# Attention values by probabilities in three 16-bit passes, twelve units of fourteen, with two tiles between turn and product

## The chip, the cores and the metric

One Trainium2 chip, one of its cores. The metric is the device time of the whole program in microseconds, the median of several runs. Engines: TensorE (PE: matmuls, its weight loads are PEld), VectorE (DVE), ScalarE (ACT), GpSimd (POOL) and SyncE (SP, which issues the DMAs).

## The reference

A float32 model on 256 tokens of width 1024, in two blocks, two layers each:

```python
for l in range(2):                                   # first block
    x = x + 0.5 * swiglu(rms_norm(x), ...)           # stages F0, F2
    x = x + hybrid_mixer(rms_norm(x), ...)           # stages A0, A1: gmlp branch and an 8-head attention over the top 64 keys
    x = x + 0.5 * swiglu(rms_norm(x), ...)           # stages F1, F3
for l in range(2):                                   # second block, stages B0, B1
    h = rmsnorm(x); c = split_columns(h @ w_in)
    # four branches of 4 heads x 64: y_a, y_b (latent), y_c (compressed + selected "s" + window "w"), y_d (stick-breaking)
    p = masked_softmax(q k^T * scale + bias);  y = p @ v
    merged = sum_i sigmoid(h @ w_merge[i]) * (y_i @ w_branch[i]);  x = x + merged @ w_out
```

## The kernel before

Tokens lie along the free dimension, features along the 128 partitions. Weights stream through a ring of six chunks of 128 x 2048 float32; GpSimd splits each chunk in two halves into a 16-bit high part (the upper half of the float32, read in place) and a 16-bit low part, and the activations are stored as such pairs too. A product of weights and activations is then three 16-bit passes: high by high, high by low, low by high. A **tile** of work on TensorE (`gemm(kind, n)`) is eight steps of these three passes, 24 matmuls of 256 columns. A `merge(br, n)` is such a tile and two steps more (`prod`), 30 matmuls. A tile's PSUM bank is taken from a table by its place in `TILES_A` or `TILES_B`; in a B stage `gemm` number i waits until the result of tile i-4 has been taken out of that bank (`taken`).

Every engine's program is written out by hand in one order; semaphores tie them together.

Attention is done in **units** of four heads. A stage A0 or A1 has units 0 and 1, a stage B0 or B1 has a, s, w, b and, in another form, d: fourteen in all. A unit goes in these steps, with tiles between them so that TensorE is not idle:

- `scores(s, u)` on TensorE, in banks 4 to 7;
- scaling, mask and row maxima on VectorE (`shifts`, `shifts_a`, `biggest`), `exps` on ScalarE, `normalise` on VectorE, which writes `probs`;
- `turn(s, u)` on TensorE: twelve transposes of `probs`, into the same banks;
- `copy_turned(s, u)` on ScalarE: the turned probabilities, 128 x 1536, to SBUF (`probsT`, float32);
- `mix(s, u)` on TensorE: values by probabilities, eight float32 matmuls with 64 weight columns, even heads into partitions 0 to 63, odd heads into 64 to 127 (`mix_values`). In the trace each float32 matmul is two records;
- gating and splitting of the result (`y_parts`), after which `y_low` lets the next scores start.

In stage A, unit 1, VectorE also has the layer norm of `va`, whose standard deviation comes from ScalarE. ScalarE's order there is `copy_turned(s, 1)`, then the square root (`deviation`), then the next tiles; VectorE's is `normalise(s, 1)`, wait for `deviation`, then for each half t of the tokens a scaling and two vector products (L1778, L1780, L1781 of the profile). In stage B, `blocks()` is VectorE's taking of tile `cmp 0` (L1847).

Of the kernel before, what the change touches and what calls it, by code (L numbers as in the profile page):

```python
# [7 lines left out]
ALU = mybir.AluOpType  # L8
# [6 lines left out]
P = 128  # L15
# [36 lines left out]
def weight_pieces():  # L52
# [5 lines left out]
    for s in STAGES:  # L58
# [15 lines left out]
        elif s in MIX_B:  # L74
# [6 lines left out]
            out += plain("ag", 2) + plain("cmp", 1) + plain("cg", 2) + plain("bg", 2) + plain("dq", 2)  # L81
            out += [((s, "mla", 0), 1, 2 * 4 * P + 512, "split", (s, "bq", 3))]
            out += plain("dk", 2)
# [49 lines left out]
def tile_order():  # L133

    out = []
    for s in STAGES:
# [9 lines left out]
        elif s in MIX_B:  # L146
# [22 lines left out]
PAIR_B = {8 * br + n: 2 * ((n + 1) % 2) if br < 3 else 4 + 2 * (n % 2) for br in range(4) for n in range(8)}  # L169
GATES_B = [(kind, n) for kind in ("ag", "cg", "bg", "dg") for n in range(2)]  # L170
# [90 lines left out]
def build(nc, x_in, w_in, par_in, gm_in, grow_in, const_in, out):  # L261
    ctx = ExitStack()
    with ctx:
# [41 lines left out]

        def const(name, h=None):
# [16 lines left out]
        probs, e = area(0, 4, PACK)  # L323
        probsT, e = area(e, 4, PACK)
# [5 lines left out]
        rot, e = area(e, 13, T)  # L330
        v_tok, e = area(e, TT, 512)
        va_tok, e = area(e, TT, 512)
# [18 lines left out]
        d_qkT, e = area(e, 4, T)  # L351
        a_v, e = area(e, TT, BW)
        b_v, e = area(e, TT, BW)
        d_v, e = area(e, TT, BW)
        c_vg, e = area(e, TT, P)
        c_g, e = area(e, TT, 12)
# [104 lines left out]
        turned_copied = signal("turned_copied", units)  # L461
        mixed = signal("mixed", units)
# [82 lines left out]
        with nc.Block() as block:  # L545
# [49 lines left out]
            def _(pe):  # L595
# [215 lines left out]
                def mix(s, u, v):  # L811
                    pe.wait_ge(*turned_copied.at((s, u)))
                    mix_values(v).then_inc(mixed.by((s, u)), 1)

                def mixer_a(s):
# [30 lines left out]
                    def values(u):  # L846
                        mix(s, u, lambda t, h: v_tok[:, t, (4 * u + h) * HD:(4 * u + h + 1) * HD])
# [49 lines left out]
                def mixer_b(s):  # L897
# [108 lines left out]
                    gemm("ag", 1)  # L1006
                    mix(s, "a", lambda t, h: a_v[:, t, h * HD:h * HD + HD])
                    gemm("cmp", 0)
# [6 lines left out]
                    mix(s, "s", lambda t, h: c_vg[:, t, 0:HD])  # L1015
# [10 lines left out]
                    mix(s, "w", lambda t, h: c_vg[:, t, HD:P])  # L1026
                    gemm("dg", 1)
# [7 lines left out]
                    mix(s, "b", lambda t, h: b_v[:, t, h * HD:h * HD + HD])  # L1035
                    merge(0, 5)
# [32 lines left out]
                    for n in range(2, 8):  # L1069
                        merge(1, n)  # L1070
# [1170 lines left out]
```

## Time and profile before

| | |
|---|---|
| median of three runs | 1537.79 us (1537.47 to 1537.88) |
| profiled execution, its own time | 1536.93 us |
| its span | 1535.0 us |
| TensorE busy | 1520.4 us, 99% of the span |
| VectorE, ScalarE, GpSimd busy | 605.2, 475.9, 1024.3 us |
| chain that ended last | PE 97%, DVE 2% |
| mean granted TensorE clock | 0.999 |

The span is one execution as the hardware profiler saw it; its own time is 1.9 us more, and 0.86 us below the median. Matmul durations overlap each other, since matmuls are pipelined: what a matmul costs is the distance to the next one's start, not its duration.

### The profile page before, as it was taken

Reading aid. Unit: us, or ns where it says so; the run is one execution under the profiler, and the core shown is the slowest. Engines: PE = TensorE matmul, PEld = TensorE weight load, DVE = VectorE, ACT = ScalarE, POOL = GpSimd, SP = SyncE. Lnnn points to the kernel's source line nnn. Section 1 sums busy time; section 2 is a strip of 40 time slices with the busy share of each in tenths; the row PEclk is TensorE's granted clock in tenths of the full one; section 3 lists DMA queues with packets and bytes.
Section 4 is the critical chain, followed back from the end, with each engine's and each line's share of the span. In section 5 each row is a group of like instructions: output and inputs, shape, how many; then the busy total and the mean of one; then the engine's idle time right before and its main releaser. Section 6 shows DMA issues by size and latency. Waiting matters only on the chain.

```text
span 1535.0 us, 32326 instructions
## 1 busy us (share of the span) xinstructions
PE 1520.4 (99%) x13737; PEld 1182.3 (77%) x13739; DVE 605.2 (39%) x1473; ACT 475.9 (31%) x1245; POOL 1024.3 (67%) x557
## 2 busy tenths in 40 slices
PE   8999999999999999999999999999999999999998
PEld 6666788888666866669889966668888889888885
DVE  3332275335332333315834533224444434353432
ACT  3321163413231133204541332213443313343322
POOL 6977576566777677775666677774658665648663
PEclk9999999999999999999999999999999999999999
DMA  9656544546565565565445465554455564446451
GB/s 384 218 193 205 191 172 166 188 167 220 200 212 193 193 228 211 194 205 190 169 165 192 166 234 203 209 192 154 158 197 179 178 206 154 172 147 241 165 192 56
DMA packets 42624, 293.95 MB, mean 191 GB/s; under 512 B 4720, under 2 KB 5232, under 8 KB 8688
## 3 DMA queue, kind: packets, MB, share of 16 engines
q1 hardware_dynamic: 41616, 290.57, 53.9%
q8 instruction: 109, 1.79, 0.4%
q10 hardware_dynamic: 864, 1.30, 0.2%
q14 instruction: 35, 0.29, 0.1%
HBM read 290.81 MB, written 1.05 MB: 190 GB/s over the span
## 4 chain that ended last, share of the span: by engine, by line
PE 97%; DVE 2%; DMA 0%; issue 0%; ACT 0%; ACTq 0%; DVEq 0%
PE ps L720 25%; PE ps L614 15%; PE ps L615 15%; PE ps L616 15%; PE ps L721 13%; PE ps L633 2%; PE ps L635 2%; PE ps L634 2%; PE ps L800 1%; PE ps L806 1%; PE ps L792 1%; DVE ps L1538 1%; PE ps L790 0%; DVE hP L1543 0%; DMA xT<-in_x 0%; PE ps L764 0%
## 5 line engine op out<-in xcount | busy, mean ns | idle before, releaser
L584 POOL TENSOR_TENSOR w_low<-ring 128x1024 f16<-128x1024 f32 (+1 forms) x548 | 1018.8, 1885 | 487.2 <-DMA ring<-in_w 486.9
L614 PE MATMUL ps<-hP,ring 128*128 128x256 f16 (+1 forms) x1952 | 473.1, 257 | 0.2 <-DVE hP L1543 0.2
L615 PE MATMUL ps<-hP,ring 128*128 128x256 f16 (+1 forms) x1952 | 472.9, 257 | 0.0
L616 PE MATMUL ps<-hP,w_low 128*128 128x256 f16 (+1 forms) x1952 | 472.8, 257 | 0.0
L720 PE MATMUL ps<-hP,ring 128*128 128x512 f16 x1280 | 416.2, 379 | 0.0
L721 PE MATMUL ps<-hP,w_low 128*128 128x256 f16 x1280 | 348.9, 273 | 0.0
L720 PEld LDWEIGHTS ps<-hP,ring 128*128 128x128 bf16 x1280 | 125.2, 98 | 150.8
L614 PEld LDWEIGHTS ps<-hP,ring 128*128 128x128 bf16 x1952 | 191.7, 98 | 23.5 <-issue 6.5
L616 PEld LDWEIGHTS ps<-hP,w_low 128*128 128x128 f16 x1952 | 190.9, 98 | 15.6
L615 PEld LDWEIGHTS ps<-hP,ring 128*128 128x128 bf16 x1952 | 191.0, 98 | 15.3
L720 PE MATMUL ps<-work,ring 128*128 128x512 f16 x528 | 171.8, 379 | 0.0
L1595 DVE TENSOR_TENSOR ps<-work,ps 128x256 f32<-128x256 f32 x160 | 68.8, 430 | 239.3 <-ACT work L1194 239.3
L615 PE MATMUL ps<-work,ring 128*128 128x128 f16 (+1 forms) x704 | 149.1, 241 | 0.0
L614 PE MATMUL ps<-work,ring 128*128 128x128 f16 (+1 forms) x704 | 148.9, 241 | 0.0
L616 PE MATMUL ps<-work,w_low 128*128 128x128 f16 (+1 forms) x704 | 148.6, 240 | 0.0
L721 PE MATMUL ps<-work,w_low 128*128 128x256 f16 x528 | 143.9, 273 | 0.0
L721 PEld LDWEIGHTS ps<-hP,w_low 128*128 128x128 f16 x1280 | 125.2, 98 | 14.2
L1194 ACT ACTIVATE work<-ps 128x256 f32<-128x256 f32 x160 | 61.4, 384 | 175.7 <-PE ps L721 175.7
L720 PEld LDWEIGHTS ps<-work,ring 128*128 128x128 bf16 x528 | 51.7, 98 | 62.4
L614 PEld LDWEIGHTS ps<-work,ring 128*128 128x128 bf16 x704 | 69.2, 98 | 3.9
L1387 ACT ACTIVATE work<-ps,half_bias 128x256 f32<-128x256 f32 x64 | 30.3, 476 | 134.6 <-PE ps L616 134.6
L616 PEld LDWEIGHTS ps<-work,w_low 128*128 128x128 f16 x704 | 69.0, 98 | 3.3
(271 smaller groups left out, 1714.0 us busy)
## 6 DMA issues: line engine op xcount, KB each, us to landing
ring<-in_w SPq DMA_DIRECT2D x261, 1024.0 KB, 4.8
ring<-in_w SPq DMA_DIRECT2D x12, 512.0 KB, 3.7
con<-in_const SPq DMA_DIRECT2D x1, 2812.0 KB, 18.1
gm<-in_gm SPq DMA_DIRECT2D x2, 1024.0 KB, 17.2
ring<-in_w SPq DMA_DIRECT2D x2, 768.0 KB, 4.4
ring<-in_w SPq DMA_DIRECT2D x2, 560.0 KB, 4.7
ring<-in_w SPq DMA_DIRECT2D x2, 544.0 KB, 3.7
xT<-in_x SPq DMA_DIRECT2D x2, 256.0 KB, 4.3
```

The costliest lines, as they stand in the source:

```text
L584: nc.gpsimd.tensor_tensor(w_low[:, c % SLOTS, a:b], ring[:, c % SLOTS, a:b], w_high[:, c % SLOTS, a:b], ALU.subtract).then_inc(split.by((c ...
L614: nc.tensor.matmul(bank, w_high[:, slot, a:a + m], rhs(k, 0), start=(k == 0), stop=False)
L615: nc.tensor.matmul(bank, w_high[:, slot, a:a + m], rhs(k, 1), start=False, stop=False)
L616: mm = nc.tensor.matmul(bank, w_low[:, slot, a:a + m], rhs(k, 0), start=False, stop=(k == kt - 1))
L633: nc.tensor.matmul(bank, at_rest(0), w_high[:, slot, a:a + n], start=(k == 0), stop=False)
L634: nc.tensor.matmul(bank, at_rest(0), w_low[:, slot, a:a + n], start=False, stop=False)
L635: mm = nc.tensor.matmul(bank, at_rest(1), w_high[:, slot, a:a + n], start=False, stop=(k == DK - 1))
L720: nc.tensor.matmul(ps[:, b, :], w_high[:, slot, a:a + P], both.rearrange("p s t -> p (s t)"), start=(k == 0), stop=False)
L721: mm = nc.tensor.matmul(ps[:, b, 0:T], w_low[:, slot, a:a + P], both[:, 0, :], start=False, stop=(k == kt - 1))
L1194: nc.scalar.activation(rest[:, j % 2, i, :], ps[:, 2 * (j % 4) + i, T:2 * T], ACT.Copy).then_inc(rest_out.by((s, j, i)), 1)
L1387: nc.scalar.activation(sig2[:, p % 4, :], ps[:, b, 0:T], ACT.Tanh, scale=0.5, bias=half_bias[:, at:at + 1]).then_inc(merge_tanh.by((s, br, ...
L1595: nc.vector.tensor_tensor(both, rest[:, j % 2, i, :], both, ALU.add).then_inc(rest_in.by((s, j, i)), 1)
```

## The change

The values by probabilities product of the twelve softmax units is done in three 16-bit passes. `copy_turned` now writes the 16-bit high part, a new VectorE instruction `low_turned` writes the low part (turned probabilities in PSUM less the high part, 128 x 1536), a new GpSimd instruction `split_values` writes the values' low part once for each value tensor, and `mix` has 24 matmuls instead of 8. Between `turn` and `mix` there is one more tile in each unit; that tile is taken from the stretch before or behind, and all later tiles and merges of a B stage move up by one. Unit d stays as it was.

```diff
+                def split_values(s, kind):
+                    v, high, low = {"v": (v_tok, v_tok_h, v_tok_l), "av": (a_v, a_v_h, a_v_l), "cvg": (c_vg, c_vg_h, c_vg_l),
+                                    "bv": (b_v, b_v_h, b_v_l)}[kind]
+                    pool.wait_ge(*taken(s, (kind, 3 if kind == "v" else 1)))
+                    nc.gpsimd.tensor_tensor(low, v, high, ALU.subtract).then_inc(v_split.by((s, kind)), 1)
                 for c in range(NCHUNK):
+                    for s, kind, piece in VALUES:
+                        if c == PLACE[s, piece, 1 if kind == "v" else 0][0][0] + 3:
+                            split_values(s, kind)
...
-                def mix(s, u, v):
-                    pe.wait_ge(*turned_copied.at((s, u)))
-                    mix_values(v).then_inc(mixed.by((s, u)), 1)
+                def mix(s, u, v_of, high, low):
+                    pe.wait_ge(*v_split.at((s, v_of)))
+                    pe.wait_ge(*turned_low.at((s, u)))
+                    for h in range(0, 4, 2):
+                        for t, (out, tok) in enumerate(((slice(0, T), slice(0, T)), (slice(P, T), slice(T, PACK)))):
+                            for i, (v, part) in enumerate(((high, 0), (high, 1), (low, 0))):
+                                for g in (h, h + 1):
+                                    o = HD * (g % 2)
+                                    mm = nc.tensor.matmul(ps[o:o + HD, 4 + h // 2, out], v(t, g), probsTP[:, g, part, tok],
+                                                          start=(t == 0 and i == 0), stop=(t == 1 and i == 2))
+                    mm.then_inc(mixed.by((s, u)), 1)
...
# TensorE, stage A
                     turn(s, 0)
-                    gemm("va", 1)
+                    gemm("va", 1), gemm("va", 2)
                     values(0)
-                    gemm("va", 2)
+                    gemm("va", 3)
                     pe.wait_ge(*y_low.at((s, 0)))
                     unit(1)
-                    gemm("va", 3)
                     for n in range(5):
                         gemm("ga", n)
                     turn(s, 1)
-                    gemm("ga", 5)
+                    gemm("ga", 5), gemm("ga", 6)
                     values(1)
-                    gemm("ga", 6), gemm("ga", 7), gemm("gb", 0), gemm("gb", 1)
+                    gemm("ga", 7), gemm("gb", 0), gemm("gb", 1)
# TensorE, stage B
                     turn(s, "a")
-                    gemm("ag", 1)
-                    mix(s, "a", ...)
-                    gemm("cmp", 0)
+                    gemm("ag", 1), gemm("cmp", 0)
+                    mix(s, "a", "av", ...)
+                    gemm("cg", 0)
                     pe.wait_ge(*y_low.at((s, "a")))
                     scores(s, "s", ...)
-                    gemm("cg", 0), gemm("cg", 1), gemm("bg", 0), gemm("bg", 1), gemm("dq", 0)
+                    gemm("cg", 1), gemm("bg", 0), gemm("bg", 1), gemm("dq", 0)
                     turn(s, "s")
-                    gemm("dq", 1)
+                    gemm("dq", 1), gemm("dk", 0)
                     mix(s, "s", ...)
...
                     scores(s, "w", ...)
-                    gemm("dk", 0), gemm("dk", 1), gemm("dv", 0), gemm("dv", 1), gemm("dg", 0)
+                    gemm("dk", 1), gemm("dv", 0), gemm("dv", 1), gemm("dg", 0)
                     turn(s, "w")
-                    gemm("hid", 0), gemm("hid", 1)
+                    gemm("hid", 0), gemm("hid", 1), gemm("dg", 1)
                     mix(s, "w", ...)
-                    gemm("dg", 1)
+                    gemm("kcmp", 0), gemm("vcmp", 0)
+                    merge(0, 0)
                     scores(s, "b", ...)
-                    gemm("kcmp", 0), gemm("vcmp", 0)
-                    merge(0, 0), merge(0, 1), merge(0, 2), merge(0, 3)
+                    merge(0, 1), merge(0, 2), merge(0, 3)
                     turn(s, "b")
-                    merge(0, 4)
-                    mix(s, "b", ...)
-                    merge(0, 5)
+                    merge(0, 4), merge(0, 5)
+                    mix(s, "b", "bv", ...)
+                    merge(0, 6)
...
# ScalarE
-                    nc.scalar.activation(probsT[:, :, :], ps[:, 4:8, 0:PACK], ACT.Copy).then_inc(turned_copied.by((s, u)), 1)
+                    nc.scalar.activation(probsTP[:, :, 0, :], ps[:, 4:8, 0:PACK], ACT.Copy).then_inc(turned_copied.by((s, u)), 1)
                     take("kcmp", 0)
-                    merge(0, 0)
+                    merge(0, 0), merge(0, 1)
                     exps(s, "b")
...
# VectorE
+                def low_turned(s, u):
+                    dve.wait_ge(*turned_copied.at((s, u)))
+                    nc.vector.tensor_tensor(probsTP[:, :, 1, :], ps[:, 4:8, 0:PACK], probsTP[:, :, 0, :], ALU.subtract
+                                            ).then_inc(turned_low.by((s, u)), 1)
                         nc.vector.tensor_tensor(v, v, gmlp("ln_b"), ALU.add).then_inc(v_normed.by((s, t)), 1)
                         if t == 0:
-                            y_parts(1)
+                            low_turned(s, 1)
+                    y_parts(1)
```

The first place is VectorE's order in a stage A, unit 1, before: `normalise(s, 1)`, the layer norm's first half, `y_parts(1)`, its second half.

```order
L1689 RECIPROCAL work<-work 128x8 [waits exps_ready]
L1696 TENSOR_TENSOR work<-ps,work 128x4x128 [waits dve_chain]
L1696 TENSOR_TENSOR work<-ps,work 128x4x256
L1775 RECIPROCAL work<-work 128x2 [waits deviation]
L1778 TENSOR_SCALAR work<-work 128x512 [waits dve_chain]
L1780 TENSOR_TENSOR work<-work,gm 128x512 [waits dve_chain]
L1781 TENSOR_TENSOR work<-work,gm 128x512 [waits dve_chain]
L1741 TENSOR_TENSOR work<-ps,work 128x2x256 [waits y_high]
L1778 TENSOR_SCALAR work<-work 128x512
```

The same place in the change; L1738 is `low_turned(s, 1)`.

```order
L1726 RECIPROCAL work<-work 128x8 [waits exps_ready]
L1733 TENSOR_TENSOR work<-ps,work 128x4x128 [waits dve_chain]
L1733 TENSOR_TENSOR work<-ps,work 128x4x256
L1818 RECIPROCAL work<-work 128x2 [waits deviation]
L1821 TENSOR_SCALAR work<-work 128x512 [waits dve_chain]
L1823 TENSOR_TENSOR work<-work,gm 128x512 [waits dve_chain]
L1824 TENSOR_TENSOR work<-work,gm 128x512 [waits dve_chain]
L1738 TENSOR_TENSOR work<-ps,work 128x4x384 [waits turned_copied]
L1821 TENSOR_SCALAR work<-work 128x512
```

The new subtraction, for which `mix` waits, stands behind the wait for `deviation` and the three instructions of the layer norm's first half; `y_parts(1)` has moved behind the second half.

The second place is TensorE in the same unit: the product itself, before (sizes are out partitions x columns).

```order
L806 MATMUL ps<-work 64x256 [waits turned_copied]
L807 MATMUL ps<-work 64x128
L806 MATMUL ps<-work 64x256
L807 MATMUL ps<-work 64x128
L806 MATMUL ps<-work 64x256
L807 MATMUL ps<-work 64x128
L806 MATMUL ps<-work 64x256
L807 MATMUL ps<-work 64x128
L614 MATMUL ps<-hP,ring 128x256 [waits split,taken_act]
```

And in the change.

```order
L845 MATMUL ps<-work 64x256 [waits turned_low,v_split]
L845 MATMUL ps<-work 64x256 x5
L845 MATMUL ps<-work 64x128 x6
L845 MATMUL ps<-work 64x256 x6
L845 MATMUL ps<-work 64x128 x6
L639 MATMUL ps<-hP,ring 128x256 [waits split,taken_act]
```

Eight float32 matmuls have become 24 of 16 bits, and the first waits for VectorE and GpSimd instead of ScalarE.

## Rows read from the trace of the kernel before

**Rows 1.** Waits of TensorE, the longest of five: waiting line, releaser, total, times, longest
```profile
PE ps L682 <- DVE work L1560: 2.8, 1, 2.8
```

**Rows 2.** Timeline of TensorE around mix of A0 unit 1: start, length, engine, line
```profile
283.73 0.27 PE L616 MATMUL ps<-hP,w_low 128*128 128x256 f16 x1
283.93 0.66 PE L806 MATMUL ps<-work 128*64 128x256 f32 x4
...
285.06 0.44 PE L807 MATMUL ps<-work 128*64 128x128 f32 x4
285.44 0.28 PE L614 MATMUL ps<-hP,ring 128*128 128x256 f16 x1
```

**Rows 3.** Timeline of TensorE, B0: two 16-bit matmuls of 128 columns
```profile
1211.93 0.22 PE L1079 MATMUL ps<-work,ones 128*128 128x128 f16 x1
1211.98 0.22 PE L1080 MATMUL ps<-work,ones 128*128 128x128 f16 x1
```

**Rows 4.** Timeline of TensorE, B0: first matmul after scores s, and turn s
```profile
1101.31 0.28 PE L614 MATMUL ps<-hP,ring 128*128 128x256 f16 x1
...
1114.42 0.38 PE L800 MATMUL ps<-con,work 128*128 128x128 f32 x2
```

**Rows 5.** Groups by line and form, weight loads: count, busy us, mean ns
```profile
L908 PEld LDWEIGHTS ps<-work,w_low 128*64 128x64 f16 x8 | 0.9, 112 | 0.0
```

**Rows 6.** Groups of VectorE by form, the low part of unit d
```profile
L1998 DVE TENSOR_TENSOR work<-ps,work 128x1536 f16<-128x1536 f32 x2 | 3.5, 1758 | 0.9 <-ACT work L1444 0.9
```

**Rows 7.** Timeline of ScalarE, A0 unit 1
```profile
281.42 1.45 ACT L1222 ACTIVATE work<-ps 128x1536 f32<-128x1536 f32 x1 [0.83 <-PE ps L800]
...
284.18 0.29 ACT L1296 ACTIVATE work<-work,eps 128x2 f32<-128x2 f32 x1
```

**Rows 8.** Timeline of VectorE, A0 unit 1
```profile
284.71 1.57 DVE L1778 TENSOR_SCALAR work<-work 128x512 f32<-128x512 f32 x1
...
287.05 0.69 DVE L1781 TENSOR_TENSOR work<-work,gm 128x512 f32<-128x512 f32 x1
...
288.26 0.54 DVE L1778 TENSOR_SCALAR work<-work 128x512 f32<-128x512 f32 x1
```

**Rows 9.** Timeline of ScalarE, A1 unit 1
```profile
797.57 1.45 ACT L1222 ACTIVATE work<-ps 128x1536 f32<-128x1536 f32 x1 [0.83 <-PE ps L800]
```

**Rows 10.** Timeline of VectorE, A1 unit 1
```profile
800.87 1.77 DVE L1778 TENSOR_SCALAR work<-work 128x512 f32<-128x512 f32 x1
...
803.39 0.69 DVE L1781 TENSOR_TENSOR work<-work,gm 128x512 f32<-128x512 f32 x1
```

**Rows 11.** Timeline of VectorE, B0 unit s
```profile
1105.29 1.93 DVE L1847 TENSOR_TENSOR work<-ps,par 64x120 f32<-64x120 f32 x8
...
1110.58 1.82 DVE L1696 TENSOR_TENSOR work<-ps,work 128x512 f32<-128x512 f32 x2
```

**Rows 12.** Timeline of TensorE, B0: turn w, then kcmp, merge(0, 0) and turn b
```profile
1139.92 0.38 PE L800 MATMUL ps<-con,work 128*128 128x128 f32 x2
...
1150.50 0.29 PE L961 MATMUL ps<-work,ring 128*128 128x15 f32 x2
...
1150.93 0.28 PE L614 MATMUL ps<-hP,ring 128*128 128x256 f16 x1
...
1164.06 0.49 PE L800 MATMUL ps<-con,work 128*128 128x128 f32 x3
```

**Rows 13.** Timeline of VectorE, B0: the end of normalise, units w and b
```profile
1135.38 1.82 DVE L1696 TENSOR_TENSOR work<-ps,work 128x512 f32<-128x512 f32 x2
...
1159.16 1.82 DVE L1696 TENSOR_TENSOR work<-ps,work 128x512 f32<-128x512 f32 x2
```

**Rows 14.** Timeline of ScalarE, B0: before the exponentials of unit b
```profile
1153.77 0.47 ACT L1387 ACTIVATE work<-ps,half_bias 128x256 f32<-128x256 f32 x1 [2.67 <-PE ps L616]
```

**Rows 15.** Timeline of GpSimd, A0 unit 1
```profile
282.26 3.75 POOL L584 TENSOR_TENSOR w_low<-ring 128x1024 f16<-128x1024 f32 x2 [1.45 <-DMA ring<-in_w]
```

**Rows 16.** Windows: length, busy (count) of PE, PEld, DVE, ACT, POOL, granted clock, DMA
```profile
11.50:15.00 3.50, 3.50 (x19) 2.60 (x18) 1.61 (x5) 1.01 (x3) 3.50 (x4) 0.51 1.08 453
```

More of the change, by code:

```diff
@@ L304, in pairs, with value_parts @@
             return work[:, at:at + n * T].bitcast(F16).rearrange("p (n s t) -> p n s t", n=n, s=2), at + n * T
+        def value_parts(at, n, low_at):
+            high = work[:, at:at + TT * n].bitcast(BF16).rearrange("p (t n two) -> p t n two", t=TT, two=2)[:, :, :, 1]
+            return high, work[:, low_at:low_at + n].bitcast(F16).rearrange("p (t n) -> p t n", t=TT), low_at + n
         def const(name, h=None):
@@ L323, in build @@
         probs, e = area(0, 4, PACK)
+        probsTP = work[:, e:e + 4 * PACK].bitcast(F16).rearrange("p (h s n) -> p h s n", h=4, s=2)
         probsT, e = area(e, 4, PACK)
@@ L351, in build @@
         d_qkT, e = area(e, 4, T)
+        v_at = e
         a_v, e = area(e, TT, BW)
@@ L461, in build @@
         turned_copied = signal("turned_copied", units)
+        turned_low = signal("turned_low", units)
+        v_split = signal("v_split", [(s, u) for s in mixers for u in (("v",) if s in MIX_A else ("av", "cvg", "bv"))])
         mixed = signal("mixed", units)
@@ L1044, in mixer_b @@
                     mm.then_inc(cmp_scores.by(s), 1)
-                    merge(0, 6), merge(0, 7)
+                    merge(0, 7), merge(1, 0)
                     pe.wait_ge(*cmp_probs.at(s))
@@ L1052, in mixer_b @@
                     mm.then_inc(cmp_turned.by(s), 1)
-                    merge(1, 0)
+                    merge(1, 1)
                     pe.wait_ge(*cmp_copied.at(s))
@@ L1059, in mixer_b @@
                     mm.then_inc(cmp_mixed.by(s), 1)
-                    merge(1, 1)
+                    merge(1, 2)
                     pe.wait_ge(*y_low.at((s, "c")))
@@ L1068, in mixer_b @@
                     mm.then_inc(stick_scores.by(s), 1)
-                    for n in range(2, 8):
+                    for n in range(3, 8):
                         merge(1, n)
+                    merge(2, 0)
                     pe.wait_ge(*stick_low.at(s))
@@ L1081, in mixer_b @@
                     mm.then_inc(stick_sums.by(s), 1)
-                    merge(2, 0), merge(2, 1), merge(2, 2)
+                    merge(2, 1), merge(2, 2), merge(2, 3)
                     pe.wait_ge(*stick_probs.at(s))
                     mix_values(lambda t, h: d_v[:, t, h * HD:h * HD + HD]).then_inc(stick_mixed.by(s), 1)
-                    for p in range(19, 32):
+                    for p in range(20, 32):
                         if s == LAST_STAGE and p == 22:
@@ L1410, in mixer_b @@
                     take("dq", 1)
+                    take("dk", 0)
                     take("bv", 0), take("bv", 1)
@@ L1413, in mixer_b @@
                         swap("bq", n)
-                    take("dk", 0)
                     exps(s, "w")
@@ L1440, in mixer_b @@
                     nc.scalar.activation(ps[:, 4:8, 0:PACK], ps[:, 4:8, 0:PACK], ACT.Ln, bias=1.0).then_inc(stick_ln.by(s), 1)
-                    for p in range(11, 17):
-                        if p == 14:
+                    for p in range(12, 18):
+                        if p == 15:
                             act.wait_ge(*stick_sp.at(s))
@@ L1447, in mixer_b @@
                     nc.scalar.activation(probsT, ps[:, 4:8, 0:PACK], ACT.Exp).then_inc(stick_probs.by(s), 1)
-                    merge(2, 1), merge(2, 2)
+                    merge(2, 2), merge(2, 3)
                     y_parts(3)
-                    for p in range(19, 24):
+                    for p in range(20, 24):
                         if s == LAST_STAGE and p == 22:
@@ L1763, in mixer_a @@
                     normalise(s, 0)
+                    low_turned(s, 0)
                     y_parts(0)
@@ L1917, in mixer_b @@
                     chain.link(nc.vector.tensor_scalar(c_g, c_g, 1.0, 0.5, ALU.add, ALU.mult))
-                    gate("ag", 0), gate("ag", 1)
+                    gate("ag", 0)
+                    low_turned(s, "a")
+                    gate("ag", 1)
                     dve.wait_ge(*mixed.at((s, "a")))
@@ L1929, in mixer_b @@
                     nc.vector.tensor_tensor(blkP[:, :, 1, :], blk, blkP[:, :, 0, :], ALU.subtract).then_inc(blk_low.by(s), 1)
+                    low_turned(s, "s")
                     dve.wait_ge(*mixed.at((s, "s")))
@@ L1942, in mixer_b @@
                     gate("dg", 0)
+                    low_turned(s, "w")
+                    gate("dg", 1)
                     dve.wait_ge(*mixed.at((s, "w")))
@@ L1962, in mixer_b @@
                     y_parts(1)
-                    merge(0, 5)
+                    merge(0, 6)
                     cp, al = cmp_p.rearrange("p (h n) -> p h n", h=4), const("alibi_cmp", 4)
@@ L1987, in mixer_b @@
                     y_parts(2)
-                    merge(1, 1)
+                    merge(1, 2)
                     dve.wait_ge(*stick_scores.at(s))
@@ L1995, in mixer_b @@
                                                    ).then_inc(stick_sp.by(s), 1)
-                    merge(1, 5)
+                    merge(1, 6)
                     dve.wait_ge(*stick_high.at(s))
@@ L1999, in mixer_b @@
                                             ).then_inc(stick_low.by(s), 1)
-                    merge(1, 6), merge(1, 7)
+                    merge(1, 7), merge(2, 0)
                     dve.wait_ge(*stick_sums.at(s))
@@ L2007, in mixer_b @@
                     y_parts(3)
-                    for p in range(19, 24):
+                    for p in range(20, 24):
                         merge(p // DK, p % DK)
```

56 lines of the change are left out of this document (34 added, 22 removed), and 4 rows, old and new, of the table TILES_B.

## The prediction

> **What bounds the kernel now.** I read the page first: TensorE is busy for 99% of the span and makes 97% of the chain that ended last. Then its waits: there are five, and the longest, 2.8 us, is in the opening norm [rows 1]; none is in an attention stage. So TensorE never waits in A0, A1, B0 or B1, whatever is saved there on it counts in full, and so does every new wait: nothing behind it has slack to give a stall back. The rest is read from timelines around the units: how late the other engines may be. I write C for the moment at which ScalarE starts `copy_turned`, since TensorE, ScalarE and VectorE can all be read against it.
>
> **The product itself.** From the last matmul of the tile ahead to the first of the tile behind, a mix takes 285.44 - 283.73 = 1.71 us, less 0.11 for the matmul ahead itself: 1.60 us, of which 1.51 are from its own first matmul [rows 2]. A 16-bit pass of 128 columns is started 0.05 us after the one before, 0.055 with the third decimal lost [rows 3]; a tile of 24 passes of 256 columns takes (1114.42 - 1101.31) / 5 = 2.62 us, 0.109 each, which agrees [rows 4]. Four float32 passes over 384 columns for four heads would be 48 x 0.055 = 2.6 us one after the other; they took 1.51. So the even and the odd heads run beside each other, each half streaming 24 x 0.055 = 1.31 us, and some 0.3 are entry, first weights and exit. Three passes stream 18 x 0.055 = 0.99 us in each half. With 0.24 to 0.30 around them, a mix takes 1.23 to 1.29 us: a saving of 0.35 us, in twelve units **-4.2 us** (bounds: below).
>
> What paces 16-bit passes of 128 columns with 64 weight columns, no row shows. The nearest row for the load is 112 ns for 64 columns of 16 bits [rows 5], against 55 ns for the pass. Where it is hidden, as with full-width weights, the pass takes 0.055; where each of the six short passes of a half waited for a whole load, it would lose 6 x 0.057 = 0.34 us, and the saving would be nil. I take the hidden end, since two halves load independently and the loads of full-width passes at the same pace are hidden. The Trainium skill speaks against it: TensorEngine Tiling (Array Packing), in Restrictions and Gotchas, says that column tiling excludes the fast weight load, and TensorE: Matmul & The Clock Gate, in Back-to-back issue gap, gives about 81 ns for a sustained 128-column matmul with its load. The trace does not agree for full-width weights (55 ns) and shows nothing for half width. By 81 ns a unit would lose 0.16 us, all twelve 1.9 us, an estimate from that page.
>
> **The new link, copy then low part.** `low_turned` has the form of unit d's low part: 1.76 us on VectorE [rows 6]. Free VectorE, it ends 1.45 + 0.03 + 1.76 = 3.24 us after C. Mix began at C + 2.51 [rows 2, 7]; with one tile more it is due at C + 5.13. In units 0, a and s that leaves 1.8 us, and in b more; in w the two short tiles and dg leave about the same. VectorE stands free there, having finished `normalise` before the turn. Cost nil; if VectorE were over 1.8 us late, the rest would be a stall. The other 21 us of VectorE's new work hide in its idle time. ScalarE's copy keeps its size.
>
> **Stage A, unit 1, is the exception.** VectorE's order puts `low_turned(s, 1)` behind the wait for `deviation` and the layer norm's first half. ScalarE takes the square root only after the copy and a table load: it begins 2.76 us after C [rows 7]. The layer norm's first half ends at 287.05 + 0.69 = 287.74, C + 6.32 [rows 8]. Then 1.76 and some 0.05 to reach TensorE: 289.55, where mix is due at 281.42 + 5.13 = 286.55. A stall of 3.0 us. In A1 the half ends at 803.39 + 0.69 = 804.08, mix is ready at 805.89 and due at 797.57 + 5.13 = 802.70: 3.2 us [rows 9, 10]. Together **+6.2 us**. Behind mix on TensorE are ga 7, gb 0 and gb 1; behind `low_turned` on VectorE the second half (some 2 us, at worst 5) and `y_parts(1)`, which three tiles, 7.9 us, cover.
>
> **Stage B, tiles moved ahead of the scores.** Three units lose a tile between scores and turn.
> - s: cg 0 now precedes the scores, so bg 1 is the third tile behind them, due at 1101.31 + 5.24 = 1106.55. It needs the bank of cmp 0, i - 4 in the table, which `blocks()` gives free at 1105.29 + 1.93 = 1107.22 [rows 4, 11]; before, bg 1 was the fourth. Wait 0.7 us. The turn then comes at 1112.5; `normalise` ended at 1112.40 [rows 11] and can only be earlier. So 0.7.
> - w: turn due at 1139.92 - 2.62 = 1137.30, `normalise` ends at 1137.20 [rows 12, 13]: 0.1 to spare, nil.
> - b: three merges of 30 x 0.109 = 3.28 us from 1150.50, where kcmp stood, put the turn at 1160.35 [rows 12]. ScalarE now does one merge's tanh first, 0.43 earlier than that of rows 14, since its tile starts at 1150.50 and not at 1150.93; the exponentials behind it follow. `normalise`, 1160.98 before [rows 13, 14], ends at 1160.55, so 0.2 to 0.25 us.
>
> Two stages: **+1.9 us** (0.95 each). Bounds: 0.5 if VectorE is quicker, 3 if w stalls too.
>
> **GpSimd.** It holds at the third chunk behind the values' until they are taken, then does a 128 x 1024 subtraction (1.88 us, half of the row) ahead of that chunk's first half, another 1.88 [rows 15]. In stage A four tiles of u, 10.5 us, lie between v 3 and that chunk: nil. Without that cover, up to 4 us a stage. Its backlog is worked off long before unit 1. The number of chunks stays.
>
> **The sum.** -4.2 + 6.2 + 1.9 = +3.9 us, on the profiled execution's 1536.93 us: 1540.8. The median of the runs is 0.86 higher, so 1541.7 us. A measurement tells about 0.2%, 3.1 us, from no change. The forecast's own range is 1540 to 1543.2.
>
> **Rivals.**
> - *The clock falls behind the stall.* After the opening wait of 2.8 us and little work around it, 3.5 us went by at a granted clock of 0.51, the level of 1.2 GHz, which costs 1.7 us of full-rate work [rows 1, 16]. The new stalls of 3.0 and 3.2 us are longer, but stand among dense matmuls, unlike that one. +1.7 or +3.4: 1543.4 or 1545.1.
> - *Short passes paced by weights*, the other end above: twelve times up to 0.34 us, the whole saving: up to 1545.8, half way 1543.8. The Trainium skill's rule above is this rival; by its 81 ns it would be 1543.6, an estimate.
> - *The layer norm is undisturbed.* Its first scaling took 1.57 and 1.77 us while GpSimd was splitting (282.26 to 286.01), but 0.54 when it was not [rows 8, 10, 15]. If in the change the splits fall elsewhere, 1.0 and 1.2 us go: 1539.5. Against: the chunk that lands there is freed by the same tile, ga 3, at the same distance from the turn.
> - *Even and odd heads in turn*, as 16-bit passes: 36 x 0.055 = 1.98 + 0.3, 0.7 more than before, 12 x 0.7 = 8.2 in place of -4.2: 1554. Against: [rows 2] for float32.
> - *Faster: TensorE goes past the waiting mix.* Rows 2 show the odd heads starting before earlier instructions of the even ones. If the three tiles behind mix, which don't need it, ran ahead of it in unit 1, the 6.2 us would be gone: 1535.5. It decides from 5.1 of the 6.2 us. Against: TensorE stood still through the 2.8 us of [rows 1], although `first_norm` has matmuls on constants, which wait for nothing, behind the waiting ones.
>
> **Chances.** Forecast 0.46; clock 0.18; weights 0.10; undisturbed layer norm 0.12; in turn 0.05; past the wait 0.03; another wait or gain 0.06. The range goes from 1539.0 (undisturbed layer norm, best ends) to 1546.0 (clock twice, or weights). Slower by over 0.2%: four fifths of the forecast's, clock, weights, in turn, and a sixth of the rest, 0.72; within 0.2%: 0.22; faster: 0.06.
>
> **What would show it.** TensorE's waits: two of 3.0 to 3.2 us for VectorE's `low_turned` ahead of mix in A0 and A1; two of 0.7 for `blocks()` (bg 1); two of 0.2 for `normalise` at turn b; none at turn w or the other mixes. Mix from neighbour to neighbour about 1.25 us. Granted clock 1.0 behind the stalls. I am wrong if unit 1 does not stall, if a mix takes 1.6 us or more, or if GpSimd appears among TensorE's releasers.

## The result, and the profile after

The changed kernel takes 1545.49 us (median of 11 runs, 1541.35 to 1548.45) and the kernel before, run beside it, 1537.67 us (1536.95 to 1540.26). The ratio is 1.0047, with a 95% interval of 1.0035 to 1.0059: slower by 5 to 9 us. The forecast was 1541.7, with 1540 to 1543.2 as its own range and 1539.0 to 1546.0 as the whole one: the median lies outside the first and inside the second.

| changed kernel, profiled execution | |
|---|---|
| own time, span | 1544.26, 1542.3 us |
| TensorE busy | 1521.0 us, 99% of the span |
| VectorE, ScalarE, GpSimd busy | 628.3, 474.7, 1026.8 us |
| chain that ended last | PE 94%, DVE 3%, ACT 1% |
| mean granted TensorE clock | 0.997 |

TensorE's waits in the changed kernel: waiting line, releaser, total, times, longest. Before, the longest was 2.8 us at the start [rows 1] and no stage of attention had one.

```profile
PE ps L845 <- DVE work L1738: 6.0, 2, 3.0
...
PE ps L676 <- DVE work L1555: 2.4, 1, 2.4
...
PE ps L639 <- DVE work L1891: 1.1, 2, 0.6
```

L845 is `mix`, and it waits for `low_turned` (L1738): twice 3.0 us, in A0 and A1. L639 is tile bg 1, which waits for `blocks()`. The norm's wait of 2.4 us ahead of B0 is not new. VectorE in A0 unit 1, which answers to [rows 8]:

```profile
284.67 1.65 DVE L1821 TENSOR_SCALAR work<-work 128x512 f32<-128x512 f32 x1
...
287.09 0.69 DVE L1824 TENSOR_TENSOR work<-work,gm 128x512 f32<-128x512 f32 x1
287.70 1.75 DVE L1738 TENSOR_TENSOR work<-ps,work 128x1536 f16<-128x1536 f32 x1
```

TensorE at the same place: the last matmul of ga 6, `mix`, and the first of ga 7.

```profile
286.31 0.27 PE L641 MATMUL ps<-hP,w_low 128*128 128x256 f16 x1
289.59 2.13 PE L845 MATMUL ps<-work 128*64 128x256 f16 x24 [3.01 <-DVE work L1738]
291.65 0.39 PE L639 MATMUL ps<-hP,ring 128*128 128x256 f16 x1
```

The low part starts when the layer norm's first half is done and ends at 289.45; `mix` starts 0.14 later. It also takes 2.06 us (291.65 - 289.59). In B0, unit a, where nothing is late, it takes 1.11, and 1.31 from the start of the matmul ahead to that of the one behind, less 0.11 for the matmul ahead itself: 1.20, 1.21 with the third decimals, from neighbour to neighbour:

```profile
1106.02 0.27 PE L641 MATMUL ps<-hP,w_low 128*128 128x256 f16 x1
1106.22 1.18 PE L845 MATMUL ps<-work 128*64 128x256 f16 x24
1107.33 0.28 PE L639 MATMUL ps<-hP,ring 128*128 128x256 f16 x1
```

The slow `mix` ran at the lower clock. Windows of the changed kernel (columns as in [rows 16], the clock is the number after POOL): behind the stall of A0, behind the norm ahead of B0, behind the stall of A1.

```profile
289.00:292.60 3.60, 3.01 (x29) 2.60 (x30) 3.57 (x3) 0.84 (x2) 3.60 (x2) 0.55 0.00 0
1058.00:1061.00 3.00, 3.00 (x33) 3.00 (x31) 0.17 (x1) 0.35 (x2) 3.00 (x3) 0.54 0.03 5
809.40:813.00 3.60, 3.50 (x46) 3.19 (x47) 3.57 (x2) 0.96 (x2) 3.19 (x2) 1.00 0.02 5
```

So the clock fell to the level of 1.2 GHz behind one of the two stalls in this execution, and behind the norm; the forecast had 1.0 behind both stalls. GpSimd is not among TensorE's releasers, as forecast. Last, B0, the units s and b: bg 1 behind its wait, and turn b.

```profile
1116.71 0.27 PE L641 MATMUL ps<-hP,w_low 128*128 128x256 f16 x1
1117.54 0.28 PE L639 MATMUL ps<-hP,ring 128*128 128x256 f16 x1 [0.55 <-DVE work L1891]
...
1171.72 0.27 PE L641 MATMUL ps<-work,w_low 128*128 128x256 f16 x1
1172.07 1.53 PE L825 MATMUL ps<-con,work 128*128 128x128 f32 x12
```

bg 1 starts 0.83 us after the matmul ahead, where full rate gives 0.11: 0.72 us are lost, not the 0.55 of the list, which counts from the modelled end of that matmul. Turn b starts 0.35 us after the one ahead: 0.24 lost, which the list leaves out, since normalise ends at 1170.19 + 1.82 = 1172.01. By the same measure `mix` in A0 unit 1 is 289.59 - 286.31 - 0.20 = 3.08 us late. Stalls are measured here by the distance of starts, not by the list alone.

### The profile page after: what moved, and what is told of

Same layout as the page of the kernel before. It is cut to its first block, busy times and chain, and to the rows that moved or that the text cites. A ratio compares the mean times of both kernels' runs of the same rounds, so it can differ in the third digit from the quotient of the medians.

```text
span 1542.3 us, 32552 instructions
## 1 busy us (share of the span) xinstructions
PE 1521.0 (99%) x13835; PEld 1182.9 (77%) x13835; DVE 628.3 (41%) x1485; ACT 474.7 (31%) x1245; POOL 1026.8 (67%) x565
## 4 chain that ended last, share of the span: by engine, by line
PE 94%; DVE 3%; ACT 1%; issue 1%; DMA 0%; ACTq 0%; DVEq 0%
PE ps L745 25%; PE ps L639 14%; PE ps L640 14%; PE ps L641 14%; PE ps L746 13%; PE ps L658 2%; PE ps L660 2%; PE ps L659 2%; PE ps L825 1%; PE ps L845 1%; PE ps L817 1%; DVE ps L1575 1%; DVE hP L1580 0%; PE ps L815 0%; DMA xT<-in_x 0%
## 5 line engine op out<-in xcount | busy, mean ns | idle before, releaser
L639 PE MATMUL ps<-hP,ring 128*128 128x256 f16 (+1 forms) x1952 | 475.3, 258 | 1.3 <-DVE work L1891 1.1
L639 PEld LDWEIGHTS ps<-hP,ring 128*128 128x128 bf16 x1952 | 192.5, 99 | 25.3 <-issue 5.9
L639 PE MATMUL ps<-work,ring 128*128 128x128 f16 (+1 forms) x704 | 148.9, 241 | 0.0
L639 PEld LDWEIGHTS ps<-work,ring 128*128 128x128 bf16 x704 | 69.2, 98 | 3.9
```

Source lines behind the costliest of these rows:

```text
L639: nc.tensor.matmul(bank, w_high[:, slot, a:a + m], rhs(k, 0), start=(k == 0), stop=False)
```

## Experiments

Each kernel ran beside the kernel before on one chip, in three comparisons: the kernel before took 1538.53 us (27 runs) beside experiments 1 to 4, 1538.63 (15 runs) beside 5 to 8 and 1538.99 (21 runs) beside the controls. The mean clock of each run is known too. In the profiles 0.999 goes with one fall of 3.4 us (the kernel before) or with none (the third control), the one at the very end of every execution left aside, and each 0.001 below 1 is 0.001 x 2 x 1540 = 3 us at half rate.

**1. The low part early.** Base: the changed kernel.

```diff
                     normalise(s, 1)
+                    low_turned(s, 1)
                     dve.wait_ge(*deviation.at(s))
...
                         if t == 0:
-                            low_turned(s, 1)
-                    y_parts(1)
+                            y_parts(1)
```

> The changed kernel with one thing moved: in stage A, unit 1, VectorE makes the low part of the turned probabilities directly behind normalise, ahead of its wait for the deviation, and not behind the first half of the layer norm. My theory (VectorE's order makes the two stalls): both waits of 3.0 us ahead of mix in A0 and A1 are gone, with some 1.9 us to spare there as in unit 0, and so are the clock's falls behind them; 1541.4 us (the changed kernel without a fall) less 6.1 is 1535.3, about 0.999 of the kernel before, and the runs lie within 2 us of each other as those of the kernel before do. Rival (the stall is due to something else, such as the values' split on GpSimd or the copy): a wait of 1 us or more stays ahead of mix in unit 1, 1538 or more. Rival (the layer norm, now later, is late for the token mixing): a new wait ahead of it, up to the whole 6.

Measured: 1537.58 us (1536.59 to 1538.92), ratio 0.9993 (0.9984 to 1.0002). L845 is gone from TensorE's waits, and L639 keeps its 1.1 us. VectorE, then TensorE, in A0 unit 1:

```profile
284.34 1.76 DVE L1738 TENSOR_TENSOR work<-ps,work 128x1536 f16<-128x1536 f32 x1 [6.71 <-ACT work L1259]
```

```profile
287.99 1.18 PE L845 MATMUL ps<-work 128*64 128x256 f16 x24
```

The low part ends at 286.10 and `mix` starts 1.89 later. `y_parts(1)` went back to its old place too, but it stands behind `mix`, whose result it takes. So the place of the low part in VectorE's order makes the stall, and no wait came in its stead. With the stalls the falls of the clock in A0 and A1 are gone: from 17.70 to 1051.90 us it is 1.00 in this profile. The time is 2.3 us above the 1535.3 expected: that number started from runs without a fall, and here no run's clock was above 0.998; the kernel before, too, took 1538.53 beside it and not 1537.5. Against the changed kernel 7.9 us of medians are gone (6.7 against its second measurement, below), of which 6.1 are the stalls.

**2. `blocks()` early too.** Base: the kernel of experiment 1.

```diff
                     y_parts(0)
+                    blocks()
                     shifts(s, "s", scale, alibi_c)
                     gate("cg", 0)
-                    blocks()
```

> The kernel of the run before, and in stage B blocks() ahead of shifts s instead of behind gate cg 0 (its place in the order of VectorE's takes moved with it). My theory: VectorE has 2.2 us idle there and blocks takes 1.93, so the two waits of 0.55 us of TensorE ahead of bg 1 go and nothing new comes: 1.1 us less than the run before, 1534.2, about 0.998 of the kernel before. Rival (a new wait takes its place, as the start of the scores' shifts is late): TensorE waits at turn s, and the time is the same as or above that of the run before.

Measured: 1536.44 us (1534.92 to 1537.35), ratio 0.9986 (0.9977 to 0.9995). L639's wait on L1891 is gone. VectorE in B0, `blocks()` and the shifts of unit s:

```profile
1102.48 1.93 DVE L1891 TENSOR_TENSOR work<-ps,par 64x120 f32<-64x120 f32 x8
1104.75 1.77 DVE L1720 SCALAR_TENSOR_TENSOR ps<-ps,con 128x1536 f32<-128x1536 f32 x1 [0.35 <-PE ps L817]
```

It fits into idle time: the shifts still wait 0.35 us for TensorE's scores. The median is 1.1 us under that of experiment 1, as expected, though the intervals of both overlap; the list of waits is what shows it. Like experiment 1 it lies above the time expected (1534.2), by 2.2 us.

**3. The moved tiles alone.** The changed kernel with the product as before.

```diff
...
-                    mm.then_inc(mixed.by((s, u)), 1)
+                    pe.wait_ge(*turned_copied.at((s, u)))
+                    mix_values(v).then_inc(mixed.by((s, u)), 1)
```

`low_turned` and `split_values` are gone with it, and `y_parts(1)` stands between the two halves of the layer norm again.

> The changed kernel with the product as it was before, four float32 passes, and without the low parts of probabilities and values; the units, tiles and merges stay where the change has put them. Theory: this holds only the price of the moved tiles, 0.55 us at bg 1 in each of two stages and nothing or 0.1 at turn b: before plus 1.1 to 1.4, some 1538.6 (ratio 1.0008). Against it, the changed kernel less its stall and with its passes: 1541.4 - 6.1 + 12 x 0.39 = 1540.0, which would mean that the moved tiles or the new work on VectorE and GpSimd cost 1.4 us more than the waits show.

Measured: 1540.10 us (1538.93 to 1543.24), ratio 1.0015 (1.0006 to 1.0024). The kernel before took 1538.53 beside it: 1.6 us more, where 1.1 to 1.4 were expected and 0.72 + 0.24 in each of two stages are 1.9. The time itself is the 1540.0 of the expectation's second reading, some 2.5 us above the kernel before as it was then taken. The interval, 0.9 to 3.7 us, holds both readings, so only the waits speak for the first. TensorE waits for `blocks()` (here L1879) as in the whole change, so the tiles and not the product make that wait:

```profile
PE ps L636 <- DVE work L1879: 1.1, 2, 0.6
```

**4. Heads in turn.** Base: experiment 1; six matmuls of a head, then six of its neighbour.

```diff
-                            for i, (v, part) in enumerate(((high, 0), (high, 1), (low, 0))):
-                                for g in (h, h + 1):
+                        for g in (h, h + 1):
+                            ...
+                                for i, (v, part) in enumerate(((high, 0), (high, 1), (low, 0))):
```

> The first kernel of this call with the matmuls of a pair of heads in another order: six of the even head, then six of the odd head, instead of alternating. Theory (the two column halves run beside each other because neighbours in the queue go to different halves): a mix takes from neighbour to neighbour 36 x 0.055 + 0.22 = 2.2 us instead of 1.21, twelve of them 11.9 us more, about 1547. Rival (each half has a queue of its own, so the order within a pair doesn't matter): 1.21 us still. Middle: six matmuls are few enough to stand in the queue together, so part of the overlap stays.

Measured: 1541.0 us in one run, too few for a comparison of times; the reading is the length of a `mix`. TensorE, unit 0 of A0:

```profile
261.11 0.27 PE L660 MATMUL ps<-ring,hP 128*128 128x256 bf16 x1
261.32 1.43 PE L845 MATMUL ps<-work 128*64 128x256 f16 x24
262.68 0.29 PE L658 MATMUL ps<-ring,hP 128*128 128x256 bf16 x1
```

1.46 us from neighbour to neighbour (262.68 - 261.11 - 0.11), against 1.21 alternating and 2.2 if nothing overlapped. Both theories fall and the middle holds: the halves run beside each other over a few neighbouring matmuls. Alternating is worth 0.25 us a unit.

**5. A longer stall.** Base: the changed kernel; the low part behind the loop over both halves.

```diff
-                        if t == 0:
-                            low_turned(s, 1)
+                    low_turned(s, 1)
                     y_parts(1)
```

> The changed kernel with the low part of unit 1 in stage A made behind both halves of the layer norm. This makes the two stalls longer: the second half ends about 2 to 4 us behind the first, so TensorE should wait 5 to 7 us ahead of mix in A0 and in A1. Theory (a stall among dense matmuls lets the granted clock fall, the more surely the longer it is): nearly every run shows two more falls of about 3.4 us than a run of the kernel without the stalls; mean clock of the runs 0.993 to 0.995, and the time is 1534.5 (no stall, no fall) plus 10 to 14 of stalls plus 3.4 to 5 of falls, 1548 to 1553. Rival (the falls come from the start and the norm ahead of B0 alone): mean clock 0.996 to 0.998 as in the first run of this study, and 1545 to 1549.

Measured: 1553.72 us (1551.82 to 1556.23, four runs), ratio 1.0101 (1.0086 to 1.0116), mean clocks 0.991 to 0.994. The wait, then the windows behind the two stalls:

```profile
PE ps L845 <- DVE work L1738: 11.0, 2, 6.2
```

```profile
291.06:294.47 3.41, 3.41 (x32) 2.77 (x29) 0.69 (x1) 0.96 (x2) 1.61 (x1) 0.50 0.00 0
813.30:820.12 6.82, 5.94 (x43) 4.66 (x44) 1.43 (x2) 0.96 (x2) 0.82 (x1) 0.50 0.01 2
```

The clock fell behind both, the second time for twice as long. The rival (falls only at the start and at the norm) is out. The median is 0.7 us above the expected 1548 to 1553, and the mean clocks are lower than the 0.993 to 0.995 expected.

**6. A shorter stall.** Base: the changed kernel; the low part directly behind the first scaling.

```diff
                         chain.link(nc.vector.tensor_scalar(v, v, ...))
+                        if t == 0:
+                            low_turned(s, 1)
```

> The changed kernel with the low part of unit 1 in stage A made directly behind the first scaling of the layer norm. TensorE should wait 1.7 us ahead of mix in A0 and A1, not 3.0: less the stalls' 2.6 us in all, 1538.8 without an extra fall. Theory (a fall needs a stall long enough): 1.7 us are too short, no fall in the profile behind mix of unit 1, mean clock 0.996 to 0.999 as without the stalls, median about 1540. Rival (any stall among dense matmuls can do it): falls there still, median 1542 or more.

Measured: 1540.16 us (1539.67 to 1542.21), ratio 1.0010 (1.0000 to 1.0019), mean clocks 0.996 to 0.998 as in experiments 1 and 2.

```profile
PE ps L845 <- DVE work L1738: 3.1, 2, 1.7
```

```profile
288.00:291.40 3.40, 3.35 (x45) 3.06 (x46) 3.33 (x4) 0.96 (x2) 1.86 (x1) 1.00 0.02 7
804.90:808.30 3.40, 3.40 (x45) 3.08 (x46) 3.33 (x4) 0.96 (x2) 2.82 (x2) 1.00 0.02 5
```

No fall. Against the changed kernel 2.9 us of waits went and 5.3 us of the median (4.1 against its second measurement).

**7. One tile between turn and mix.** Base: experiment 2; in all twelve units, as here:

```diff
-                    gemm("ag", 1), gemm("cmp", 0)
+                    gemm("ag", 1)
                     mix(s, "a", ...)
+                    gemm("cmp", 0)
```

> The kernel of the second run (low part of unit 1 early, blocks early) with mix moved up by one tile in all twelve units, so that one tile stands between turn and mix, as before the change (in w the two short ones). Theory (the copy and the low part take 3.24 us behind each other, and a tile of 2.62 does not cover them; the spare time with two tiles is 1.7 to 1.9 us, 3.1 in b): a stall of 0.74 us in each of the four units of stage A, and in stage B of 0.88 in a and s, 1.1 in w and 0.2 in b; 9.0 us in all, about 1545.4. Rival (something else hides the link): no waits ahead of mix, 1536.4 as with two tiles.

Measured: 1548.0 us (1546.04 to 1549.05, five runs), ratio 1.0062 (1.0049 to 1.0074). The wait, and the window behind unit w's 1.01 us of stall in B0:

```profile
PE ps L845 <- DVE work L1742: 8.3, 10, 1.0
```

```profile
1150.16:1153.56 3.40, 3.40 (x32) 2.79 (x32) 0.00 (x0) 0.00 (x0) 3.40 (x3) 0.50 0.96 342
```

Ten waits of 0.74 to 1.01 us; unit b's, 0.2, is too short for the list. By the distance of starts all twelve are 9.3 us, as expected; the time is 2.6 us above the expected 1545.4, with mean clocks of 0.994 to 0.997. This is what the second tile is there for: with one, the 16-bit product would cost 9 us of waits and save 4.4. One of the ten had a fall behind it.

**8. Two passes.** Base: experiment 2. The pass with the low part of the values is left out, so this kernel does not compute the whole product.

```diff
-                            for i, (v, part) in enumerate(((high, 0), (high, 1), (low, 0))):
+                            for i, (v, part) in enumerate(((high, 0), (high, 1))):
```

> The kernel of the second run without the third pass of mix, that of the probabilities' high part by the values' low part: this part of the computation is left out. Theory (each half streams its columns at 0.055 us for 128, and loads are hidden): a mix takes 6 x 0.055 = 0.33 us less, 0.88 from neighbour to neighbour; twelve units 4.0 us, 1532.4. Rival (weights or a fixed price for each matmul pace the passes): a third of the whole, 0.40 us or more less in each, 4.8 us. Rival (entry and exit dominate): under 0.25.

Measured: 1531.11 us (1530.02 to 1531.33, five runs), ratio 0.9951 (0.9938 to 0.9963). TensorE, unit 0 of A0:

```profile
260.95 0.27 PE L660 MATMUL ps<-ring,hP 128*128 128x256 bf16 x1
261.15 0.85 PE L845 MATMUL ps<-work 128*64 128x256 f16 x16
261.94 0.29 PE L658 MATMUL ps<-ring,hP 128*128 128x256 bf16 x1
```

0.88 us from neighbour to neighbour, 0.33 less, as the streaming of columns says. Loads do not pace these passes, though each is longer than one: in the changed kernel a weight load for `mix`, 64 columns, took 110 ns (median), and a pass of 128 columns 55.

**9 to 11. Controls.** The kernel before, the changed kernel and the kernel of experiment 2, each unchanged.

> A control: the kernel before, unchanged, in the place of a changed one. In the runs so far every profile of a kernel with the moved tiles has a fall of the granted clock behind the norm ahead of B0 (a wait of 2.4 us, the same in all of them), and the profile of the kernel before has none; at the start all but one have one. Theory A (it is chance that the profile of before has none; in its runs of 1538.5 us it falls there too): this kernel's runs show the same mix of mean clocks as the kernel before, some 0.999 and some 0.998, the ratio is 1.000, and its profile may or may not have the fall. Theory B (the place of a kernel in the comparison, not the kernel, makes the fall): this kernel has hardly a run at 0.999, and its median is 1 us or more above that of its own copy.

> The changed kernel again, unchanged, beside the control. Theory A: median about 1545, runs between 1541.4 (no fall behind any wait) and 1548.5 (falls behind both stalls of stage A and behind the norm), mean clock down to 0.993, each fall of 3.4 us adding 1.3 to 2 us. The profile, which fell behind the stall of A0 alone the first time, may show A1 or both. Theory B: the same shift as in the control, if that shows one.

> The kernel of the second run (low part of unit 1 early, blocks early) once more, beside the control, for its ratio to the kernel before: theory 0.9980 to 0.9990, between what its waits and its product save (3.1 us of 1537, 0.9980) and what it measured (0.9986). If the control shows a shift by its place, this ratio is to be read against the control's.

Measured: the kernel before against itself 1538.71 us beside 1538.99, ratio 0.9999 (0.9989 to 1.0010); the changed kernel 1544.27 us (1543.70 to 1547.09, five runs), ratio 1.0038 (1.0026 to 1.0050); the kernel of experiment 2 1535.75 us (1532.11 to 1537.25), ratio 0.9976 (0.9967 to 0.9985), where 0.9980 to 0.9990 was expected. The place in the comparison shifts nothing. The window behind the norm ahead of B0 in the kernel before:

```profile
1052.30:1055.68 3.38, 3.38 (x32) 3.32 (x30) 1.13 (x4) 0.54 (x2) 3.38 (x3) 0.50 0.00 0
```

It falls there too: the profile that the forecast was made from is an execution without a fall that this kernel has in others. The changed kernel's windows behind A0, A1 and the norm, with a fall behind each:

```profile
288.70:295.52 6.82, 5.90 (x43) 4.60 (x44) 5.66 (x5) 0.96 (x2) 3.85 (x2) 0.50 0.00 0
810.95:814.35 3.40, 3.40 (x33) 2.73 (x28) 3.37 (x2) 0.96 (x2) 2.93 (x2) 0.50 0.02 5
1060.12:1063.52 3.40, 3.40 (x33) 3.40 (x34) 0.53 (x4) 0.54 (x3) 3.40 (x3) 0.50 0.02 5
```

And the third control, at the start and behind the norm, with no fall in either:

```profile
11.50:15.00 3.50, 3.19 (x27) 2.44 (x26) 2.09 (x6) 1.12 (x4) 3.50 (x4) 1.00 1.08 453
1048.00:1051.40 3.40, 3.37 (x54) 3.37 (x55) 1.37 (x7) 0.72 (x4) 3.40 (x3) 1.00 0.02 5
```

The kernel of experiment 2 is the fastest of the three: 2.1 and 3.2 us under the kernel before in two comparisons.

## Why the prediction was right, and what it left out

**The product (-4.2).** Right. Eight units went from 1.60 us to 1.21, s from 1.44 to 1.11 and w from 1.49 to 1.21: 8 x 0.39 + 2 x 0.34 + 2 x 0.29 = 4.4 us. The forecast took 1.60 us before and 1.25 after for all twelve; s and w were shorter before and all were shorter after, and the two errors nearly cancel. Experiment 8 shows the reason: 0.33 us for six passes of 128 columns in each half, 0.055 each. The rival of passes paced by weights is out, and so is the Trainium skill's rule behind it (TensorEngine Tiling (Array Packing), Restrictions and Gotchas) as a price in this kernel: with 64 weight columns a pass took 0.055 us here, the same as full-width ones. The heads-in-turn rival is out by the 1.21, and experiment 4 gives the size of what it was about.

**Unit 1 of stage A (+6.2).** Right in place, mechanism and size: 6.0 us by the list of waits, 3.1 each by the starts, where 3.0 and 3.2 were forecast. In experiment 1 the instruction stands earlier and they go; in 5 it stands later and they grow; in 6 it stands in between and they shrink. The undisturbed layer norm did not come: its first scaling took 1.65 us. TensorE did not go past the waiting `mix`: nothing of its starts in the 3.01 us ahead of it.

**Stage B (+1.9).** bg 1 lost 0.72 us (forecast 0.7), turn b 0.24 (0.2 to 0.25), turn w nothing. Stage B0 can be closed between two norms. The kernel before, then the third control:

```profile
1050.52 0.38 PE L651 MATMUL ps<-ones,acc 128*128 128x1 f32 x2 [2.42 <-DVE work L1518]
...
1290.42 0.38 PE L651 MATMUL ps<-ones,acc 128*128 128x1 f32 x2 [0.16 <-DVE acc L1518]
```

```profile
1048.03 0.38 PE L676 MATMUL ps<-ones,acc 128*128 128x1 f32 x2 [2.42 <-DVE work L1555]
...
1286.85 0.38 PE L676 MATMUL ps<-ones,acc 128*128 128x1 f32 x2 [0.16 <-DVE acc L1555]
```

239.90 against 238.82: 1.08 less. Four products save 0.39 + 0.39 + 0.34 + 0.29 = 1.41, and turn b takes 0.24 back: 1.17. 0.09 is left over.

**The sum and the clock.** -4.4 + 6.1 + 1.9 = 3.6 us, and the changed kernel's two runs with a mean clock of 0.999 took 1541.35 and 1541.53: 3.7 and 3.9 us above the kernel before's median beside them, where the forecast's sum was 3.9. The rest of the 7.8 is the clock, and the two first profiled executions show where. From the norm ahead of A0 to the one behind it in the kernel before, then the same around A0 and around A1 in the changed kernel:

```profile
182.24 0.33 PE L651 MATMUL ps<-ones,acc 128*128 128x1 f32 x2
...
351.74 0.34 PE L651 MATMUL ps<-ones,acc 128*128 128x1 f32 x2
```

```profile
182.58 0.34 PE L676 MATMUL ps<-ones,acc 128*128 128x1 f32 x2
...
355.87 0.34 PE L676 MATMUL ps<-ones,acc 128*128 128x1 f32 x2
...
702.52 0.33 PE L676 MATMUL ps<-ones,acc 128*128 128x1 f32 x2
...
874.30 0.34 PE L676 MATMUL ps<-ones,acc 128*128 128x1 f32 x2
```

The kernel before takes 169.50 us, in A1 too. The changed kernel takes 171.78 in A1, where the clock held: 2.3 more, the stall less what two products save. In A0, where it fell for 3.4 us, it takes 173.29: the fall behind the stall cost another 1.5. In its second profile, with falls of 6.8 and 3.4 us, the stages take 174.75 and 173.22; less 168.73 each, which a stage takes in experiment 1, and stalls of 3.2 and 2.9, the two falls cost 4.4 us. The fall behind the norm ahead of B0 is priced by the first control, which has it. There the way between the two norms is

```profile
1050.49 0.38 PE L651 MATMUL ps<-ones,acc 128*128 128x1 f32 x2 [2.42 <-DVE work L1518]
...
1292.02 0.27 PE L651 MATMUL ps<-ones,acc 128*128 128x1 f32 x1 [0.16 <-DVE acc L1518]
```

241.53 - 239.90 = 1.63 us longer. Both prices are near the rival's 1.7. The 7.3 us between the two first spans then close: 3.8 in A0, 2.3 in A1, 1.3 in B0 (the fall behind the norm less what the stage gains), -0.4 in B1 and 0.3 ahead of A0.

The step that failed is the choice between the forecast and its rival *the clock falls behind the stall*: the rival got 0.18 and should have been the likeliest. Behind the six stalls of 2.8 us or more in three profiles of such kernels the clock fell five times. The argument against the rival, dense matmuls around the stall, was wrong: they did not protect it. So the direction and every term of the sum were right, but the time lies in the stated range only because the range took in this rival: 1545.49 is next to the rival's 1545.1 and outside the forecast's own 1540 to 1543.2. A second omission was in the base: the forecast took the granted clock of one profile of the kernel before as its normal, while it too falls behind the norm in many runs, and a median near 1538.5 in later comparisons shows it. Both profiles of the changed kernel have that fall, so not all of the clock's share is the stalls': the medians of experiment 1 leave 0.6 to 1.8 us for the falls behind the two (7.9 or 6.7 less 6.1), the two profiles 1.5 and 4.4.

**What stays open.** Which falls each single run had is known only for the profiled ones. In eleven of thirteen profiles the clock fell behind the norm ahead of B0, whichever kernel it was. Experiments 1, 2 and 6 have no run at 0.999 in 33, the kernel before beside them has 14 in 42, which is hardly chance; yet the kernel of experiment 2, run again as the third control, has two in ten, and the kernel before in that comparison four in 32. So the clock also costs these kernels something apart from the stalls in some comparisons, and why was not settled. For that reason the savings of experiments 1 and 2 are known to no better than a microsecond: the sum of the terms gives 2.5 and 3.9 us under the kernel before, measured were 1.0 and 2.1, and 3.2 in the control.

## What to carry to other kernels

- Where an operation gets one more link, put that link first on its engine, ahead of waits on other engines: the same instruction in the same kernel cost 6 us of stalls behind half a layer norm and nothing some 3 us earlier. Look at what stands ahead of it in the engine's order, not at the engine's busy share (41% here).
- A stall of some microseconds on a saturated TensorE can cost more than its length: behind stalls of 3 us a fall of the clock came in three of four cases and cost 1.5 us or more. Count it as likely, and take several executions of the kernel before as the base, since one may be without falls that are usual.
- In products of 64 weight columns, alternate the two halves matmul by matmul.

## What the hardware showed unexpectedly

- The clock's answer to a stall amid dense matmuls: five falls behind six stalls of 2.8 to 6.2 us, none behind two of 1.4 and 1.7, one behind ten of 0.7 to 1.0. The wait in the opening norm, where less work stands around it, tells the same: a fall near it in the eleven profiles where the list gives it 2.2 to 3.4 us, none in the two with 1.8 and 1.9 (experiment 7 and the third control). Some falls lasted 3.4 us and some 6.8. The same stall of the same kernel fell in one execution and not in another (A1: 1.00 in the first profile of the changed kernel, 0.50 in the control).
- Halves of the array overlap only over a few matmuls in the order of issue: 1.21 us alternating, 1.46 with six of one half and then six of the other.
- VectorE's layer norm, with all its operands in SBUF, is slowed while GpSimd works; the low part, which reads PSUM, is not. The twelve low parts of the changed kernel took 1.75 to 1.76 us, wherever they stood. In experiment 1 one took 1.76 with GpSimd busy (283.85 to 287.59), the scaling right behind it 1.67, the second half's, begun before GpSimd's next, 0.54, and the same multiplication by `ln_g` took 0.69 us without GpSimd and 2.26 with it:

```profile
287.91 0.69 DVE L1824 TENSOR_TENSOR work<-work,gm 128x512 f32<-128x512 f32 x1
...
291.02 2.26 DVE L1824 TENSOR_TENSOR work<-work,gm 128x512 f32<-128x512 f32 x1
```

```profile
290.56 4.47 POOL L609 TENSOR_TENSOR w_low<-ring 128x1024 f16<-128x1024 f32 x2 [2.98 <-DMA ring<-in_w]
```
